# The first expert set's last quarter in four pieces, and the second set's fourth expert loaded in its ring slot

## The edit

The gate and up weights of set 0 that belonged to ring slot 3 (the last quarter of the contraction) are loaded in four transfers into other memory: 1 MB over `hT`, 0.5 MB over `yg`, and 0.25 MB each over `keysT` and `zkv`. Their semaphore is `pieces_in`. Slot 3 is loaded, at the point of the trunk where it was loaded before, with the fourth expert of set 1, and the issues of set 1 later on leave it out. The matrices `sel` and `sel_last` move out of `hT` into the end of `wup`, some small arrays of the routing change places there, and on VectorE `selected(NG - 1)` and `weighted(0)` come later, the latter behind the last gate and up product of set 0; `count_late` comes earlier.

```diff
--- before.py
+++ after.py
@@ -74,7 +74,7 @@
 
 EXTRA = 4
 
-FIRST_SET = ["extra0", 2, "extra3", "extra1", 3, "extra2", 0, 1, 4, 5]
+FIRST_SET = ["extra0", 2, "extra3", "extra1", 3, "extra2", 0, 1, "hT", 4, 5, "junk", "yg"]
 GU_SLOT = [0, 1, 2, 3]
 D_SLOT = [4, 4, 5, 5]
 LAST_D_SLOT = [1, 2]
@@ -222,11 +222,17 @@
         xg = gf[:, 0:1024].rearrange("p (k s) -> p k s", k=KC)
         yg = gf[:, 1024:2048]
         hTf = hT[:].rearrange("p k t -> p (k t)")
-        sel = hTf[:, 0:256].rearrange("p (a e s) -> p a e s", a=TT, e=XG)
         selw = hTf[:, 256:512].rearrange("p (a e s) -> p a e s", a=TT, e=XG)
         hidT_last = hTf[:, 512:768].rearrange("p (f s) -> p f s", f=2)
         xg_last = hTf[:, 768:1792].rearrange("p (k s) -> p k s", k=KC)
-        sel_last = hTf[:, 1792:2048].rearrange("p (a e s) -> p a e s", a=TT, e=XG)
+
+
+        def place_of_first(j, k):
+
+            if j < 2:
+                return hTf[:, (2 * j + k) * 512:(2 * j + k + 1) * 512]
+            return yg[:, k * 512:(k + 1) * 512] if j == 2 else (kf, zf)[k]
+
         xe = [xn[:, 0, :], xn[:, 1, :]]
         sw = kf[:, 0:256]
         hid = zf[:, 0:256]
@@ -245,11 +251,13 @@
         eg = rf[:, 96:104].rearrange("p (a n) -> p a n", a=TT)
         rw = rf[:, 104:120].rearrange("p (n a) -> p n a", a=TT)
         cnt = rf[:, 120:121]
-        lg = rf[:, 128:192].rearrange("p (a n) -> p a n", a=TT)
-        off = rf[:, 192:256].rearrange("p (a n) -> p a n", a=TT)
-        lm = rf[:, 256:320].rearrange("p (a n) -> p a n", a=TT)
-        oh1 = rf[:, 320:384].rearrange("p (a n) -> p a n", a=TT)
-        oh2 = rf[:, 384:448].rearrange("p (a n) -> p a n", a=TT)
+        oh1 = rf[:, 128:192].rearrange("p (a n) -> p a n", a=TT)
+        oh2 = rf[:, 192:256].rearrange("p (a n) -> p a n", a=TT)
+        lg = rf[:, 256:320].rearrange("p (a n) -> p a n", a=TT)
+        off = rf[:, 320:384].rearrange("p (a n) -> p a n", a=TT)
+        lm = rf[:, 384:448].rearrange("p (a n) -> p a n", a=TT)
+        sel_last = rf[:, 0:256].rearrange("p (a e s) -> p a e s", a=TT, e=XG)
+        sel = rf[:, 256:512].rearrange("p (a e s) -> p a e s", a=TT, e=XG)
         asg_exact = nc.alloc_sbuf_tensor_at("asg_exact", [P, TT, E], F32R, offset=nc.lookup_mloc(bckvT).addr)
         asg = asg_exact[:].bitcast(F32)
         rk = bckvT[:, 64:128].rearrange("p (a n) -> p a n", a=TT)
@@ -285,8 +293,10 @@
         fgain_in = sig("fgain_in", 0, 16)
         up_in = sig("up_in", 1, 16)
         cb_in = sig("cb_in", 1, 16)
-        SLOT_LOADS = [TRUNK_IN_SLOT[s] + len(IN_RING) + 2 * (s in LAST_D_SLOT) if s < 4 else NG - 1 for s in range(RING)]
+        SLOT_LOADS = [TRUNK_IN_SLOT[s] + len(IN_RING) - (s == 3) + 2 * (s in LAST_D_SLOT) if s < 4 else NG - 1
+                      for s in range(RING)]
         slot_in = [sig(f"slot_in{s}", SLOT_LOADS[s], 16) for s in range(RING)]
+        pieces_in = sig("pieces_in", 4, 16)
         extra_in = [sig(f"extra_in{n}", len(IN_EXTRA), 16) for n in range(EXTRA)]
         xn_dve = sig("xn_dve", 1)
 
@@ -431,8 +441,10 @@
 
             if g in IN_EXTRA:
                 eng.wait_ge(extra_in[n], at(extra_in[n], l, IN_EXTRA.index(g) + 1))
+            elif g == 0 and n == 3:
+                eng.wait_ge(pieces_in, at(pieces_in, l))
             else:
-                eng.wait_ge(slot_in[n], at(slot_in[n], l, TRUNK_IN_SLOT[n] + IN_RING.index(g) + 1))
+                eng.wait_ge(slot_in[n], at(slot_in[n], l, TRUNK_IN_SLOT[n] + IN_RING.index(g) + (n < 3)))
 
         def used_up(g, n):
 
@@ -572,12 +584,28 @@
                                 sp.wait_ge(proj_used, at(proj_used, l, 8))
                             sp.dma_start(room_of(extra[n][:]), piece_of_set(NG - 1, n)).then_inc(extra_in[n], 16)
                             continue
+                        if s == "hT":
+                            sp.wait_ge(half_ps, at(half_ps, l))
+                            sp.dma_start(hTf.rearrange("p (e n) -> p e n", e=2),
+                                         piece_of_set(0, 3)[:, 0:2, :]).then_inc(pieces_in, 16)
+                            continue
+                        if s == "junk":
+                            sp.wait_ge(sums_act, at(sums_act, l))
+                            for k, place in enumerate((kf, zf)):
+                                sp.dma_start(place, piece_of_set(0, 3)[:, 3, k * 512:(k + 1) * 512]).then_inc(pieces_in, 16)
+                            continue
+                        if s == "yg":
+                            sp.wait_ge(route_ps, at(route_ps, l))
+                            sp.dma_start(yg, piece_of_set(0, 3)[:, 2, :]).then_inc(pieces_in, 16)
+                            continue
                         if s >= WAYS:
                             sp.wait_ge(half_ps, at(half_ps, l))
                         else:
                             i = NT - 1 - (NT - 1 - s) % WAYS
                             sp.wait_ge(lo_made, at(lo_made, l, 2 * i + 2))
-                        if s < 4:
+                        if s == 3:
+                            sp.dma_start(slot(s), stream[l * PER_LAYER + NT + PER_SET + s]).then_inc(slot_in[s], 16)
+                        elif s < 3:
                             sp.dma_start(room_of(ring[:, s, :]), piece_of_set(0, s)).then_inc(slot_in[s], 16)
                         else:
                             sp.dma_start(slot(s), stream[l * PER_LAYER + NT + s]).then_inc(slot_in[s], 16)
@@ -597,7 +625,7 @@
                     order = IN_EXTRA if g in IN_EXTRA else IN_RING
                     ahead = order[order.index(g) - 1]
                     landed = extra_in if g in IN_EXTRA else slot_in
-                    for n in range(4):
+                    for n in range(3 if isinstance(g, int) and g == 1 else 4):
                         sp.wait_ge(gu_ps, at(gu_ps, l, used_up(ahead, n)))
                         if g in BY_CHUNKS:
                             sp.dma_start(room_of(slot_of_set(g, n)), piece_of_set(g, n)).then_inc(landed[n], 16)
@@ -871,7 +899,9 @@
                 bank, rows = (6, xg_last) if is_last(g) else (2, xg)
                 for k in range(2 * q, 2 * q + 2):
                     for j in range(XG):
-                        if g in BY_CHUNKS:
+                        if g == 0 and q == 3:
+                            w = place_of_first(j, k % 2)
+                        elif g in BY_CHUNKS:
                             w = slot_of_set(g, q).rearrange("p (e k n) -> p e k n", e=XG, k=2)[:, j, k % 2, :]
                         else:
                             w = slot_of_set(g, j).rearrange("p (k n) -> p k n", k=KC)[:, k, :]
@@ -1872,17 +1902,18 @@
                     V.wait_ge(sel_sb, at(sel_sb, l, turn_of(g) + 2))
 
                 V.wait_ge(sel_sb, at(sel_sb, l, 2))
-                selected(NG - 1)
                 for q in range(4):
                     gathered_first(q)
                 weigh(l)
+                count_late(l)
+                V.wait_ge(flag_sb, at(flag_sb, l))
+                selected(NG - 1)
+                V.wait_ge(gu_ps, at(gu_ps, l, 4))
                 weighted(0)
                 selected(1)
                 hidden(0)
                 gathered(NG - 1, 0)
                 gathered(NG - 1, 1)
-                count_late(l)
-                V.wait_ge(flag_sb, at(flag_sb, l))
                 late_flag = V.value_load(flag[0:1, 0:1], min_val=0, max_val=1)
 
                 def one_set(g, first, last):
```

## What the kernel has to compute

```python
def hier_moe(h, w_group, b_group, w_router, b_router, w_gate, w_up, w_down):
    bsz, seq, d = h.shape
    t = h.reshape(-1, d)
    p_grp = jax.nn.softmax((t @ w_group).astype(jnp.float32) + b_group.astype(jnp.float32), axis=-1)
    pg, gsel = lax.top_k(p_grp, 1)
    ...
    pe, esel = lax.top_k(jax.nn.softmax(e_in, axis=-1), TOP_K_EXPERT)
    ...
    a = jnp.einsum('td,edf->tef', t, w_gate)
    u = jnp.einsum('td,edf->tef', t, w_up)
    hh = jax.nn.silu(a) * u * combine[:, :, None].astype(t.dtype)
    y = jnp.einsum('tef,efd->td', hh, w_down)
    return y.reshape(bsz, seq, d)

def reference(x, ...):
    for l in range(DEPTH):
        h = rmsnorm(x, attn_norm_g[l])
        ...
        x = x + mix @ w_out[l]
        x = x + hier_moe(rmsnorm(x, ffn_norm_g[l]), ...)
    return rmsnorm(x, final_norm_g)
```

## Where the time went without the edit

| what | value |
|---|---|
| time, median of 3 runs | 945.83 us (945.6 to 946.36) |
| the profiled execution's own time | 944.36 us |
| its span in the trace | 942.5 us |
| TensorE busy | 843.5 us (90%) |
| VectorE, ScalarE, GpSimd busy | 340.5, 285.9, 339.2 us |
| bytes moved by DMA, mean rate | 282.86 MB, 300 GB/s |
| chain of waits, by what it passes through | TensorE 65%, DMA 25%, VectorE 4% |

### Profiler output for the unedited kernel

One profiled execution on the slowest core, in us unless ns is written; L12 is line 12 of the kernel. 1 busy time (PEld: TensorE's weight loads), 2 busy tenths in 40 slices (PEclk: granted clock), 3 DMA queues, 4 the chain that ended last, 5 costly groups with the idle time before them and its releaser, 6 DMA issues.

```text
span 942.5 us, 11588 instructions
## 1 busy us (share of the span) xinstructions
PE 843.5 (90%) x4838; PEld 569.3 (60%) x4838; DVE 340.5 (36%) x632; ACT 285.9 (30%) x452; POOL 339.2 (36%) x103
## 2 busy tenths in 40 slices
PE   4999999999989887679889999999998998778785
PEld 3899878778854333323269987777887543333321
DVE  3069627515242221212220984363243322221113
ACT  3344645644311000000163455445443000000002
POOL 3788454678600000000068873375874000000000
PEclk9999999999979999889989999999999999998999
DMA  9774222439879999999994542243698899999995
GB/s 355 303 257 182 95 90 90 178 135 395 352 304 430 430 424 430 424 428 414 409 365 183 197 161 90 90 165 111 262 401 351 332 427 429 426 430 426 417 414 205
DMA packets 33657, 282.86 MB, mean 300 GB/s; under 512 B 2352, under 2 KB 2608, under 8 KB 20032
## 3 DMA queue, kind: packets, MB, share of 16 engines
q1 hardware_dynamic: 32848, 277.82, 73.3%
q0 software_dynamic: 752, 4.23, 1.3%
HBM read 280.99 MB, written 1.05 MB: 299 GB/s over the span
## 4 chain that ended last, share of the span: by engine, by line
PE 65%; DMA 25%; DVE 4%; ACT 2%; SPq 1%; POOL 1%; issue 1%; DVEq 0%; POOLq 0%; ACTq 0%
PE ps L685 62%; DMA ring<-in_stream 19%; DMA extra<-in_stream 5%; DVE gates L1668 1%; POOL w_lo L632 1%; PE ps L1082 1%; SPq L595 1%; DVE xn L1720 1%; SPq L605 1%; DVE xn L1641 0%; ACT ps L1337 0%; ACT w_hi L1247 0%; PE ps L733 0%; PE ps L749 0%; PE ps L832 0%
## 5 line engine op out<-in xcount | busy, mean ns | idle before, releaser
L632 POOL TENSOR_TENSOR w_lo<-ring,w_hi 128x2048 fp32r<-128x2048 f32 (+1 forms) x71 | 319.7, 4503 | 145.9 <-ACT w_hi L1247 144.2
L1247 ACT ACTIVATE w_hi<-ring 128x2048 fp32r<-128x2048 f32 (+1 forms) x71 | 132.7, 1869 | 143.7 <-PE ps L685 141.4
L685 PE MATMUL ps<-w_hi,hT_hi 128*128 128x512 f32 (+1 forms) x352 | 115.7, 394 | 3.1 <-POOL w_hi L648 3.1
L685 PE MATMUL ps<-w_hi,hT_lo 128*128 128x512 f32 (+1 forms) x352 | 112.0, 383 | 0.0
L685 PE MATMUL ps<-w_lo,hT_hi 128*128 128x512 f32 (+1 forms) x352 | 87.6, 380 | 0.0
L685 PE MATMUL ps<-ring,zkv 128*32 128x512 f32 x448 | 80.3, 603 | 7.8 <-ACT zkv L1247 6.2
L1854 DVE TENSOR_TENSOR x<-x,ps 128x512 f32<-128x512 f32 x56 | 38.5, 688 | 117.9 <-PE ps L685 116.8
L685 PE MATMUL ps<-gates,keysT 128*128 128x512 f32 x128 | 62.2, 613 | 18.9 <-ACT gates L1247 11.1
L685 PE MATMUL ps<-ring,gates 128*32 128x512 f32 x512 | 63.5, 646 | 16.1 <-DMA ring<-in_stream 16.1
L649 POOL DMA_DIRECT2D wup<-in_up x2 | 1.2, 612 | 206.9 <-PE ps L685 206.9
L685 PEld LDWEIGHTS ps<-w_hi,hT_hi 128*128 128x128 f32 x352 | 66.1, 191 | 15.9 <-POOL w_hi L648 3.5
(11 more groups left out here) (225 smaller groups left out, 1160.4 us busy)
## 6 DMA issues: line engine op xcount, KB each, us to landing
ring<-in_stream SPq DMA_DIRECT2D x92, 2048.0 KB, 12.7
extra<-in_stream SPq DMA_DIRECT2D x32, 2048.0 KB, 23.8
ring<-in_stream SPq DMA_DIRECT2D x8, 1024.0 KB, 23.8
ring<-in_stream SPq DMA_DIRECT2D x4, 1552.0 KB, 21.0
wup<-in_up POOLq DMA_DIRECT2D x2, 1280.0 KB, 12.5
x<-in_x SPq DMA_DIRECT2D x1, 1024.0 KB, 4.9
cbias<-in_rel POOLq DMA_DIRECT2D x2, 512.0 KB, 17.2
out_dram<-gates SPq DMA_DIRECT2D x2, 512.0 KB, 2.8
```

What stands on the lines that cost most here:

```text
L632: pool.tensor_tensor(part_of(w_lo, n), raw_half(n), part_of(w_hi, n).bitcast(F32), ALU.subtract).then_inc(lo_made, 1)
L685: return pe.matmul(out, lhsT, rhs, start=start, stop=stop)
L1247: return act.activation(out, in_, ACT.Copy, scale=scale)
```

## A guess before measuring

From 323 us to the first layer's end the weight stream was taken as bounded by DMA, with a hole at 268 to 276 us before. The sum was 945.8 - 1.4 - 1.9 = 942.5 us, range 938.5 to 945.5 us.

## On the chip

About level: a run takes 0.2% less time than it did.

| | before | after |
|---|---|---|
| time, median of 20 runs | 945.40 us | 942.56 us (941.77 to 944.60) |
| span of the profiled execution | 942.5 us | 940.1 us |
| TensorE busy | 843.5 us | 843.1 us |
| bytes moved by DMA, packets | 282.86 MB, 33657 | 282.86 MB, 34009 |
| chain of waits | TensorE 65%, DMA 25% | TensorE 67%, DMA 23% |

The ratio of after to before is 0.998, with a 95% interval of 0.9973 to 0.9987: the kernel became faster, by 1.9 us by the ratio (1.2 to 2.6 us) and by 2.8 us by the medians. The ratio is the safer of the two, since the 20 times of the kernel before fall into two groups (eight from 942.4 to 943.5 us, twelve from 944.0 to 946.5 us) and their median lies in the upper one; by the means, 944.63 and 942.88 us, it is 1.8 us. That is about a fifth of the 9.8 us that two blocks of 2 MB take at full rate.

What follows compares the result with a forecast made beforehand.

Steps and rivals of the forecast that it cites:

- The side: Whole kernel: faster than before, chance 0.72; within 0.2% 0.18, slower 0.10.
- The stream had a hole of 5.4 us at 268 to 276 us, and one block more in the trunk would put it 4.9 us ahead.: Weight stream, 268 to 276 us: 5.4 us without work; one 2 MB block moved in front puts it 4.9 us ahead.
- Most of the lead is lost at the down issue at 323 us, which waits for TensorE and not for DMA.: Down issue at 322.98 us: stays where it is, behind a product that waited for ScalarE, so most of 4.9 us is lost.
- A hole of about 3 us.: In front of the down issue at 322.98 us: a new hole of about 3 us opens in the weight stream.
- What is gained is the backlog at the down issue: 9.2 less 7.8, so 1.4 us, and 9.7 less 7.8, so 1.9 us.: Down issues of both layers: only the queue's backlog there is gained, 1.4 us and 1.9 us.
- The first term: First layer's down issue at 322.98 us: backlog gained, 9.2 us to land against 7.8 on an empty queue, 1.4 us.
- the second term: Second layer's down issue: backlog gained, 9.7 us to land less 7.8, so 1.9 us.
- TensorE's work up to the down issue does not change.: TensorE from 268 us to the down issue at 322.98 us: work unchanged, so the issue stays where it is.
- The pieces land near 277 us and are used near 280; the later work on VectorE is hidden.: Set 0's pieces: no TensorE wait; later `weighted(0)` costs the hidden product about 0.5 us, hidden behind set 7's gather.
- the rival: Pieces land after TensorE wants them, some 2 us delay in each layer, about 948 us; chance of slower 0.10.

Runs made afterwards that it cites:

- the arrangement alone: The kernel before with only the moved selection matrices and the changed order on VectorE, all loads as before: 944.87 us against 944.57 us, ratio 1.0002.

## Review

### Why the prediction was right

The forecast was 942.5 us, 3.3 us less than before. The kernel went from 945.40 to 942.56 us, ratio 0.998 (0.9973 to 0.9987). The side holds, and so does the mechanism: what counts of a block moved early is only the work that the DMA queue still has when the next down blocks are issued. That the time came out within 0.1 us is luck. The forecast counted from 945.8 us, the median of three runs, and the kernel before took 944.53 and 944.57 us in its 23 and 18 later runs; the gain by the ratio is 1.9 us (1.2 to 2.6), and the 3.3 us of the forecast lie outside that. Two errors of 1.3 and 1.4 us cancelled. By steps:

- *The stream had a hole of 5.4 us at 268 to 276 us, and one block more in the trunk would put it 4.9 us ahead.* Right: in the changed kernel DMA is busy there. It was filled at 356 GB/s, 1.3 us less than full rate would move, a cost that the prediction did not have. With the pieces alone and no block moved ahead, the kernel took 948.43 us against 944.57 us, so the pieces cost 3.9 us where the queue stays full. Here they seem to have done no harm, since the lead was more than could be kept: without pieces, but with the same block taken out of the stream, the kernel gained no more than this (944.04 us against 944.53).
- *Most of the lead is lost at the down issue at 323 us, which waits for TensorE and not for DMA.* Right, and it is the main cause of the small gain. The changed kernel has a new hole of 2.5 us at 320 to 326 us, and of 3.0 us in the second layer. With 2 MB a layer cut out of set 1, ahead of that issue, the kernel took 944.04 us against 944.53; with 2 MB a layer cut out of set 3, behind it, 935.40 us. And when one block of set 3 was issued into the hole, the changed kernel went to 938.49 us, 6.0 us less than before and 4 us less than the change alone by the ratios, while the same order in the kernel before gave 945.27 us, no gain. So of the 9.8 us that two blocks take, about 4 were lost in the holes at the two down issues. Another 3.9 us is what the pieces cost, which shows once the holes are closed; the prediction named the small rows only as a risk of landing late.
- *A hole of about 3 us.* The forecast put all of the lost lead there. Another 0.9 us went between 290 and 294 us, where DMA moved 324 GB/s and before 442; set 1 has three blocks and not four there to bridge the time until its down issue at 289.54 us. With the fourth block of set 1 cut out of the kernel before, the same stretch ran at 311 GB/s.
- *What is gained is the backlog at the down issue: 9.2 less 7.8, so 1.4 us, and 9.7 less 7.8, so 1.9 us.* The first term measured 1.3 us on the way from the down issue to layer 2. The second was sized too large: it measured 0.9 us on the way to the end, half of its size, and 0.6 us against the trace in which only the places and the order on VectorE were changed (152.89 us), although the down block of layer 2 did land after 8.0 us and no longer after 9.7. The yardstick of 7.8 us is itself loose: a block of 2 MB issued on an emptied queue took 7.5 to 8.5 us in these traces. The sum of the two ways is 2.2 us, which fits the 1.9 us by the ratio; where the rest of the second term went inside a full queue is not settled.
- *TensorE's work up to the down issue does not change.* It does not by instructions: 843.5 and 843.1 us busy. But the down issue did not stay where it was: in layer 1 the way from the rank products to it was 56.46 us before and 55.64 us after, because TensorE's clock rose earlier (told at the end); in layer 2, 55.51 and 55.67 us.
- *The pieces land near 277 us and are used near 280; the later work on VectorE is hidden.* Right: the last one landed at 276.2 us, and the pieces were first used at 279.3 us without a wait. The moved matrices and the VectorE order alone took 944.87 us against 944.57 us. So the rival, pieces that come too late and a time of 948 us, did not come about.

Three things stay open. With the fourth block of set 1 cut out of the kernel before, which should have given at least what the change gave, the gain measured 0.5 us (ratio 0.9987 to 1.0005) against the change's ratio of 0.9973 to 0.9987. The two intervals touch, and the traces give both the same gain behind the down issue (1.5 and 0.9 against 1.3 and 0.9 us). In the trace of the cut kernel 1.2 us were lost to TensorE's clock in layer 2's trunk, and its mean granted clock was lower in all its executions (0.964 against 0.968); how much that cost in each was not shown. Then, where the 3.9 us of the pieces fall: in their trace 1.0 us behind the down issue of layer 1 and 3.6 us behind that of layer 2, while the backlogs grew by 2.1 and 1.2 us. And what the pieces' low rate comes from, small transfers or short rows, was not taken apart. The Trainium skill, "DMA: Bandwidth & Descriptors", section Bandwidth, gives 341 GB/s for a transfer of 1 MB and 138 GB/s for 64 KB against 425 GB/s for 16 MB, measured on single transfers issued from GpSimd, and advises transfers of 1 MiB and more. The 241 GB/s seen from 272 to 274 us, while the two pieces of 0.25 MB and the one of 0.5 MB were under way behind a block, agree with its direction.

### What to carry to other kernels

Work moved ahead of a hole in a transfer stream is kept only as far as the next issue that waits for compute: add up what is issued ahead of that issue, and the gain is at most about the backlog that the queue has there, to be read as the landing time of its first transfer less that on an empty queue (here 1.4 + 1.9 us by that reading, and 1.9 us measured). To keep more, give the queue something to do at that issue, here by one block issued out of turn; by itself such an order gained nothing. A price in the transfers themselves, as of the pieces here, shows only when the hole is gone. And take the base of a sum from as many runs as its terms need: three runs put it 1.3 us too high here, as much as one of the terms. Cutting the same transfer ahead of and behind the suspected wait is a cheap way to find out which bytes count.

### What the runs showed of the hardware

A busy queue does not mean full rate: while the last pieces were moved, DMA was busy 0.98 of the time from 268 to 276 us and moved 356 GB/s, with 352 packets more in the whole execution for the same 282.86 MB. Not all of that is due to pieces. The first block behind an emptied queue starts in the same way; in the kernel before, the first block of set 1, issued at 274.75 us, gave

```profile
275.00:276.00 1.00, 1.00 (x11) 1.00 (x11) 0.20 (x1) 0.00 (x0) 0.00 (x0) 1.00 1.10 213
```

2 MB on an emptied queue took 7.5 to 8.5 us from issue to landing over these traces, against 4.9 us that it adds to a full one. The Trainium skill, "DMA: Bandwidth & Descriptors", section Anatomy of one DMA — SWDGE (gpsimd) path, fits about 2.0 us plus bytes over 436 GB/s, 6.8 us here as an estimate; it is made for GpSimd's path, and SyncE's took 0.7 to 1.7 us more in these traces.

TensorE's clock falls to its lower level (granted clock 0.50, 1.2 of 2.4 GHz) during the routing, and rises again in the first products of set 0; when it falls and rises differs between traces. Ahead of the fall TensorE was busy without a break, in the end with products of 36 columns. The windows from 262 and 272 us of the kernel before, and the same of the changed kernel, which fell earlier and rose earlier:

```profile
262.00:263.00 1.00, 0.92 (x8) 0.80 (x8) 0.42 (x3) 0.48 (x1) 0.49 (x1) 1.00 1.03 442
...
272.00:273.00 1.00, 1.00 (x9) 0.33 (x12) 0.42 (x1) 0.00 (x0) 0.00 (x0) 0.50 0.00 0
```

```profile
262.00:263.00 1.00, 0.99 (x5) 0.85 (x4) 0.00 (x1) 0.94 (x1) 0.02 (x1) 0.50 1.24 512
...
272.00:273.00 1.00, 1.00 (x13) 0.40 (x16) 0.42 (x1) 0.00 (x0) 0.00 (x0) 1.00 0.95 186
```

The first gate and up product of set 0, which runs at 272 us, took 2.74 us before and 1.92 us after. Whether this 0.8 us is an effect of the change is not settled. Layer 2 of the kernel before had 1.92 us too. But in layer 1 the eight traces part by the moved matrices and the order on VectorE: in the four kernels with them the product took 1.92 to 2.19 us and the way from the rank products to the down issue 55.64 to 55.91 us, in the four without them 2.41 to 2.76 and 56.13 to 56.49 us. An effect of that on the whole time was not seen, as the arrangement alone took 944.87 us against 944.57 us; in the changed kernel the earlier fall had also cost 0.5 us in the routing (a product of 2.56 us against 2.03). The Trainium skill, "TensorE: Matmul & The Clock Gate", Part 1: The HAM clock gate, says that the activity window runs freely and that the count of slow matmuls differs from run to run of the same kernel. No run here shows that, as there is one trace for each kernel.
